# Five pairs of value pieces as one moving operand of 512 columns, one PSUM bank for each token block

## The chip, the cores and the metric

The kernel runs on one core of one Trainium2 chip. The metric is the device time of one execution in microseconds (us); lower is better. The engines of a core have queues of their own and meet only at semaphores: TensorE (PE in the profile, PEld its weight loads), VectorE (DVE), ScalarE (ACT), GpSimd (POOL) and the queue of SyncE (SP), which issues nearly all DMA transfers.

## The reference, cut to what matters

256 tokens of width 1024 pass through three layers, in float32. The parts that matter here are three places at which tokens are projected to values, and their neighbours:

```
# layer 2, stick-breaking attention, 16 heads of 64
hn = rmsnorm(x, odd_norm)
q, k, v = split(hn @ odd_w_in, 3)                 # 1024 -> 3 x 1024
x = x + stick_breaking_attention(q, k, v) @ odd_w_out
# layer 3, mixer
proj = rmsnorm(x, g_mix) @ w_in                   # q_g k_g (256), v_g r_g (512), a_lr (16), q_m k_m v_m (512), z_g z_m (1024)
o_g = rmsnorm(gla_chunked(q_g, k_g, v_g, log_a)) * silu(r_g)
merged = sigmoid(z_g) * (o_g @ w_proj_gla) + sigmoid(z_m) * (moba(q_m, k_m, v_m) @ w_proj_moba)
x = x + merged @ w_out
# memory attention: keys and values of 256 memory rows
k, v = split(mem_n @ w_ckv, 2)                    # 1024 -> 2 x 512
x = x + softmax_attention(rmsnorm(x, g_cross) @ w_cq, k, v) @ w_co
# then 32 experts, two for each token, and a last norm
x = x + hier_moe(rmsnorm(x, g_moe))
```

Around them stand two dense gated layers (`ffn0`, `ffn1`, width 2816). The weights of all experts are read, 201 MB of the 343 MB that the kernel moves.

## The kernel before, in words

The kernel is written by hand, one instruction stream for each engine, in one order for all stages. Tokens are kept as 8 tiles of 128 features by 256 tokens.

**Pieces.** Weights come in pieces of 128 x 2048 floats (1.05 MB). A piece number `k` counts in the order `STREAM`; its raw copy lies in slab `k % 6` of a ring (`RING = 6`). SP loads piece `k` when piece `k - 6` has been used, which the semaphore `piece_used` counts.

**Split pieces.** From `ffn0` on, a product of floats is made of three passes of single-pass matmuls: both operands are split in a rounded high half and the rest. ACT rounds the raw slab into one of four slabs `piece_hi` (`piece_hi_part`, line 875; it waits for the load and until the split piece four before has been used). DVE subtracts (`piece_lo_part`, line 2240), writes the rest over the raw slab and counts the semaphore `split`. PE waits for `split` in `split_piece`. `three_passes` (lines 1448 to 1450) issues high x high, high x rest, rest x high. The tokens have the same two halves, `HT_hi` and `HT_lo` (for the memory rows `HTm_hi` and `HTm_lo`).

**Releases.** `owe()` notes that a piece is done, and `pay_piece` adds the notes of all pieces done so far to `piece_used` at the first matmul of the next tile. What waits for `piece_used` is ACT's rounding of the piece four later, SP's load of the piece six later and, near the end, SP's loads of expert weights: `put` loads slab 4 when `mem_v` 0 has been used, slabs 5, 10 and 11 when `mem_v` 1 has.

**Tiles.** Results go to PSUM banks, four of them in turn, in the order `TILE_PLAN`; `open_tile` waits until the tile four before has been emptied (ACT or DVE, as the plan says).

**The five sites.** `token_major_split(name, 2)` multiplies two pieces of 256 output columns one after the other, with the tokens as the stationary operand (128 x 128) and the piece as the moving one (256 columns): for each piece two token blocks, 8 feature tiles, three passes, 48 matmuls. A bank then holds both token blocks of one piece. The sites are `odd_v0` and `odd_v1` (values of the two halves of the heads in layer 2), `g_v` and `g_r` (values and gates of the mixer) and `mem_v`. PE's order around them:

- `odd_q0`, `odd_k0`, scores of `sb0`, **`odd_v0`**, `odd_q1`, `odd_k1`, transposes of the probabilities (`turn_probs`, line 1592), weighted values (lines 1605, 1606), scores of `sb1`, **`odd_v1`**, half of `odd_out`, transposes, weighted values, the rest of `odd_out`. Between scores and transposes ACT (lines 1058 to 1078) and DVE (lines 2555 to 2560) turn scores into probabilities in two parts of four heads.
- after `ffn1`: the pair `g_q`, `g_k`, then `spread_roots(4)` (line 1331, which spreads the reciprocal roots of the norm over all rows), **`g_v`**, **`g_r`**, `g_alr`, `m_q` 0, `g_a`, `m_q` 1, `m_k` and so on.
- `mem_k`, `c_q`, scores, **`mem_v`**, transposes of the probabilities (line 1919), weighted values, `c_out`, the router, the experts.

DVE's order at `g_v` is written out by hand:

```
            piece_lo_part("g_v", 0)
            keep_roots(4)
            by_root("g_q", 0, g_q, 0.125)
            piece_lo_part("g_v", 1)
            by_root("g_k", 0, g_k)
            o.mark(ve.memset(g_att, 0.0))
            for name, i in (("g_r", 0), ("g_r", 1), ("m_q", 0)):
                piece_lo_part(name, i)
            b = full_tile(ve, "g_alr", 0)
```

`keep_roots` (line 2144) waits for `spread_roots` and copies its result; `by_root` (line 2593) empties a tile with these roots. The line after the block empties `g_alr` (line 2605), and `m_q` 1, `m_k` 0 and `m_k` 1 are subtracted behind it. ACT's order there is: round `g_v` 1, `g_r` 0, `g_r` 1; then four times empty a tile (`g_v` 0, `g_v` 1, `g_r` 0, `g_r` 1) and round a later piece (`m_q` 0, `m_q` 1, `m_k` 0, `m_k` 1).

**The experts.** 8 teams of 4 experts, with weights loaded straight from SP's queue into slabs that come free. The first team's pieces are loaded during the last stages before; the loads of the second wait for buffers that the first team's matmuls free.

Of the kernel before, what the change touches and what calls it, by code (L numbers as in the profile page):

```python
# [11 lines left out]
ALU = mybir.AluOpType  # L12
ACT = mybir.ActivationFunctionType
AX = mybir.AxisListType

P = 128
T = 256
D = 1024
KT = D // P
# [21 lines left out]
RING = 6  # L41
HI_SLABS = 4
PIECE = 2048
# [27 lines left out]
FIRST_PIECE = {}  # L71
# [98 lines left out]
def build(nc, a, out):  # L170
    with ExitStack() as ctx:
# [3 lines left out]
        def sb_over(name, shape, first, floats):  # L175

            return nc.alloc_sbuf_tensor_at(name, shape, F32R, offset=first + 4 * floats)
# [121 lines left out]

        alr_hi, alr_lo = (sb_over(f"alr_{part}", [P, KT, 16], fixed_byte, 128 * i) for i, part in enumerate(("hi", "lo")))  # L300
        piece_hi = sb_over("piece_hi", [P, HI_SLABS, PIECE], ring_byte, PIECE * (SLABS - HI_SLABS))
        piece_lo = [sb_over(f"piece_lo{i}", [P, PIECE], ring_byte, PIECE * i) for i in range(RING)]
        HT_GAP = (HT_byte - ring_byte) // 4 - PIECE * RING
        HT_both = sb_over("HT_both", [P, 2, HT_GAP], ring_byte, PIECE * RING)
        HT_hi, HT_lo = (HT_both[:, part, 0:KT * T].rearrange("p (k t) -> p k t", k=KT) for part in range(2))
# [124 lines left out]
        def full_tile(eng, name, i):  # L430
            eng.wait_ge(bank_full, full_count(name, i))
            return bank(name, i)
# [368 lines left out]
        def _(act):  # L801
# [251 lines left out]
            for half in range(2):  # L1053
                name = f"sb{half}"
                four = lambda v, part: v[:, 4 * part:4 * part + 4, :]
                for part in range(2):
                    act.wait_ge(sb_scored, 2 * half + part + 1)
                    o.done(act.activation(four(A1, part), four(S1, part), ACT.Abs))
                    o.done(act.activation(four(A1, part), four(A1, part), ACT.Exp, scale=-1.0))
                for part in range(2):  # L1060
                    act.activation(four(A1, part), four(A1, part), ACT.Ln, bias=one[:, 0:1]).then_inc(sb_soft, 1)
                if half == 0:
                    piece_hi_part("odd_k1", 0)
                b = full_tile(act, f"odd_v{half}", 1)
                act.wait_ge(normed, 6)
                for tb in range(2):
                    ins = act.activation(ov[:, tb, 512 * half + 256:512 * half + 512], b[:, tb * 256:tb * 256 + 256],
                                         ACT.Copy, scale=ms[:, 22 + tb:23 + tb])
                ins.then_inc(emptied["a"], 1)
                if half == 0:  # L1070
                    piece_hi_part("odd_k1", 1)
                    piece_hi_part("odd_v1", 0)
                else:
                    for n in (2, 3):
                        piece_hi_part("odd_out", n)
                for part in range(2):
                    act.wait_ge(sb_left, 2 * half + part + 1)
                    act.activation(four(S1, part), four(S1, part), ACT.Exp).then_inc(sb_expd, 1)
                if half == 0:
                    piece_hi_part("odd_v1", 1)  # L1080
                pt_odd(name, A1, 384)
                for i in range(2):
                    out_hi_part(name + "_o", i, 4 * half + 2 * i)
                if half == 0:
                    for n in (0, 1):
                        piece_hi_part("odd_out", n)
# [23 lines left out]
            piece_hi_part("g_r", 1)  # L1110
            for name, dst, later in (("g_v", g_v, "m_q"), ("g_r", g_r, "m_k")):
                for i in range(2):
                    empty_scaled(name, i, dst)
                    piece_hi_part(later, i)
            wait_emptied(act, "g_r", 1)
            act.activation(at(14336, 2, 512), g_r, ACT.Sigmoid).then_inc(r_sig, 1)
# [75 lines left out]
            empty("c_q", 1, c_q[:, 2:4, :], 2)  # L1192
            piece_hi_part("c_out", 0)
            softmax_exp("c", S3, 4, ((0, T), (T, 2 * T)), scale=float(P) ** -0.5).then_inc(expd, 1)
            empty("mem_v", 1, c_v[:, :, 256:512], 2)
            pt_odd("c", PT3, 512, 4)
            piece_hi_part("c_out", 1)
            for i in range(2):
# [74 lines left out]
        def _(pe):  # L1273
# [217 lines left out]
            def feature_major_split(name, count, hi=HT_hi, lo=HT_lo, first=0, after=None):  # L1491

                for i in range(first, first + count):
# [11 lines left out]
                    ins.then_inc(bank_full, 1)  # L1505
                    owe()

            def token_major_split(name, count, hi=HT_hi, lo=HT_lo, first=0):

                for i in range(first, first + count):  # L1510
                    wh, wl = split_piece(FIRST_PIECE[name] + i, KT)
                    b = open_tile(pe, name, i)
                    for tb in range(2):
                        t = slice(tb * P, (tb + 1) * P)
                        for kt in range(KT):
                            ins = three_passes(b[:, tb * 256:(tb + 1) * 256], (hi[:, kt, t], lo[:, kt, t]),
                                               (wh[:, kt, :], wl[:, kt, :]), kt == 0, kt == KT - 1)
                            if tb == kt == 0:
                                pay_piece(ins)
                    ins.then_inc(bank_full, 1)  # L1520
                    owe()
# [245 lines left out]
            for half in range(2):  # L1767
                name = f"sb{half}"
                for part in range(2):
                    wait_emptied(pe, f"odd_q{half}", part)  # L1770
                    wait_emptied(pe, f"odd_k{half}", part)
                    scores(name, lambda h: oq[64 * (h % 2):64 * (h % 2) + 64, 4 * half + h // 2, :],
                           lambda h: ok[64 * (h % 2):64 * (h % 2) + 64, 4 * half + h // 2, :],
                           range(4 * part, 4 * part + 4))

                token_major_split(f"odd_v{half}", 2)
                if half == 0:
                    feature_major_split("odd_q1", 2)
                    feature_major_split("odd_k1", 2)
                else:  # L1780
                    output_part_split("odd_out", range(2), 0, 0, 3, MT_hi, odd_lo_of)
                for part in range(2):
                    turn_probs(name, S1, (sb_expd, 2 * half + part + 1), range(4 * part, 4 * part + 4))
                wait_all_emptied(pe, f"odd_v{half}")
                weighted_values(name, A1, lambda h, kb: ov[:, kb, 512 * half + 64 * h:512 * half + 64 * h + 64])
# [3 lines left out]
            norm(4, wait=False, closes="ffn1")  # L1789
            feature_major_pair(4, (("g_q", 0), ("g_k", 0)))  # L1790
            spread_roots(4)
            token_major_split("g_v", 2)
            token_major_split("g_r", 2)
            b = open_tile(pe, "g_alr", 0)
            for kt in range(KT):
                ins = three_passes(b[0:16, 0:T], (alr_hi[:, kt, :], alr_lo[:, kt, :]),
# [106 lines left out]
            for h in range(MEM_HEADS):  # L1903
# [6 lines left out]
                    if h == tb == 0:  # L1910
                        pay_piece(ins)
                ins.then_inc(bank_full, 1)
            token_major_split("mem_v", 2, HTm_hi, HTm_lo)
            pe.wait_ge(probs, 2)
            for h in range(MEM_HEADS):
                b = open_tile(pe, "c_pt", h)
# [194 lines left out]
        def _(ve):  # L2111
# [425 lines left out]
            for half in range(2):  # L2537
# [7 lines left out]
                else:  # L2545
                    for n in (0, 1):
                        piece_lo_part("odd_out", n)
                b = full_tile(ve, f"odd_v{half}", 0).rearrange("p (a c) -> p a c", a=2)
                ve.tensor_tensor(ov[:, :, 512 * half:512 * half + 256], b,
                                 ms[:, 22:24].unsqueeze(2).to_broadcast([P, 2, 256]), ALU.mult).then_inc(emptied["v"], 1)  # L2550

                for part in range(2):
                    S, A, R = (flat(v[:, 4 * part:4 * part + 4, :]) for v in (S1, A1, R1))
# [220 lines left out]
            wait_emptied(ve, "c_s", 3)  # L2774
            spans = ((0, T), (T, 2 * T))
            maxima(S3, 4, spans, scale=float(P) ** -0.5)
            empty("mem_v", 0, c_v[:, :, 0:256], 2)
            piece_lo_part("c_out", 0)
            normalise(S3, 4, spans, 2)
            pt_even("c", PT3, 512, 4)  # L2780
# [192 lines left out]
```

## Time and profile before

| | |
|---|---|
| median of 3 runs | 1299.41 us (1299.08 to 1301.24) |
| profiled execution: from the first to the last instruction | 1298.8 us |
| PE busy | 1136.3 us (87%) |
| DVE busy | 690.4 us (53%) |
| ACT busy | 463.9 us (36%) |
| mean granted clock of TensorE | 0.938 of full speed |
| moved by DMA | 343.48 MB, mean 264 GB/s |

The profiled execution has its span as its time, 0.6 us under the median of the runs. Times of rows count from the start of that span. Line numbers are those of the kernel before. PE's rows overlap, since matmuls are pipelined: the step from one start to the next is what a matmul takes of the engine, not its own duration.

### The profile page before, as it was taken

The numbers are of one execution on the slowest core, as the hardware profiler recorded it, in microseconds if no ns is written. First come the engines' busy times: TensorE is split into PE (matmuls) and PEld (weight loads), VectorE is DVE, ScalarE is ACT, GpSimd is POOL, SyncE is SP. The second block draws the span as 40 slices with busy tenths as digits, with TensorE's granted clock in tenths as the row PEclk, the third lists the DMA queues.
The fourth block names the chain that finished last, engine by engine and source line by source line (L and its number), as shares of the span: only waits on it lengthen the run. The fifth ranks groups of instructions, "written<-read, shape, count | busy, mean of one in ns | idle before, by whom it ended". The sixth has DMA issues, their size and how long they took to land.

```text
span 1298.8 us, 18670 instructions
## 1 busy us (share of the span) xinstructions
PE 1136.3 (87%) x7742; PEld 876.6 (67%) x7742; DVE 690.4 (53%) x976; ACT 463.9 (36%) x618; POOL 47.4 (4%) x101
## 2 busy tenths in 40 slices
PE   9999999999999999999999999999647556656656
PEld 8978888888998888888999999974213122222212
DVE  7966777778788687777477687642011010101022
ACT  6574433335766443334454545431010010101011
POOL 6410000000000000000000000001000000000000
PEclk9999999999999999999999999989788787778788
DMA  8434455554534365556653566899999999999996
GB/s 259 153 109 140 163 195 195 194 194 162 162 130 158 120 217 180 180 184 202 226 163 98 195 219 232 317 405 430 430 431 430 431 430 431 431 432 429 432 428 261
DMA packets 129373, 343.48 MB, mean 264 GB/s; under 512 B 10642, under 2 KB 99876, under 8 KB 115476
## 3 DMA queue, kind: packets, MB, share of 16 engines
q1 hardware_dynamic: 127516, 337.83, 68.0%
q0 software_dynamic: 1536, 4.33, 1.0%
q8 instruction: 54, 0.88, 0.3%
q10 hardware_dynamic: 248, 0.28, 0.1%
q14 instruction: 19, 0.16, 0.0%
HBM read 341.36 MB, written 2.62 MB: 265 GB/s over the span
## 4 chain that ended last, share of the span: by engine, by line
PE 68%; DMA 21%; DVE 5%; ACT 3%; issue 1%; SPq 1%; ACTq 0%; DVEq 0%
PE ps L1546 12%; PE ps L1448 10%; PE ps L1450 10%; PE ps L1449 10%; DMA arena<-in_w_exp_up_dram 8%; DMA arena<-in_w_exp_down_dram 7%; DMA arena<-in_w_exp_gate_dram 6%; PE ps L2027 6%; PE ps L1548 6%; PE ps L2057 3%; PE ps L1345 1%; PE ps L1360 1%; DVE piece_lo L2240 1%; SPq L631 1%; PE ps L1315 1%
## 5 line engine op out<-in xcount | busy, mean ns | idle before, releaser
L2240 DVE TENSOR_TENSOR piece_lo<-ring,piece_hi 128x2048 fp32r<-128x2048 f32 x118 | 266.6, 2285 | 24.1 <-ACT piece_hi L875 23.6
L875 ACT ACTIVATE piece_hi<-ring 128x2048 fp32r<-128x2048 f32 x118 | 223.3, 1914 | 125.0 <-PE ps L1450 74.5
L2027 PE MATMUL ps<-ring,arena 128*32 128x512 f32 x768 | 141.0, 712 | 103.7 <-DMA arena<-in_w_exp_up_dram 35.1
L1546 PE MATMUL ps<-HT_both,piece_hi 128*128 128x512 f32 x640 | 226.9, 399 | 0.0
L1548 PE MATMUL ps<-HT_both,piece_lo 128*128 128x256 f32 x640 | 179.7, 281 | 0.0
L2027 PEld LDWEIGHTS ps<-ring,arena 128*32 128x32 f32 x768 | 37.4, 128 | 198.7 <-issue 198.1
L1546 PEld LDWEIGHTS ps<-HT_both,piece_hi 128*128 128x128 f32 x640 | 120.3, 188 | 29.6
L1548 PEld LDWEIGHTS ps<-HT_both,piece_lo 128*128 128x128 f32 x640 | 120.9, 189 | 0.7
L1448 PE MATMUL ps<-HT_both,piece_hi 128*128 128x256 f32 x368 | 104.8, 285 | 0.0
L1449 PE MATMUL ps<-HT_both,piece_hi 128*128 128x256 f32 x368 | 104.1, 283 | 0.0
L1450 PE MATMUL ps<-HT_both,piece_lo 128*128 128x256 f32 x368 | 104.1, 283 | 0.0
L2057 PE MATMUL ps<-ring,arena 128*32 128x512 f32 x320 | 58.7, 721 | 37.4 <-DMA ring<-in_w_exp_down_dram 18.4
L2899 DVE SCALAR_TENSOR_TENSOR arena<-ps,sm,arena 128x512 f32<-128x512 f32 x8 | 6.0, 751 | 129.1 <-PE ps L2027 129.1
L1448 PEld LDWEIGHTS ps<-HT_both,piece_hi 128*128 128x128 f32 x368 | 70.6, 192 | 1.2 <-issue 1.1
L2902 DVE COPY arena<-ps 128x512 f32<-128x512 f32 x8 | 5.5, 692 | 123.9 <-PE ps L2057 123.5
L1448 PE MATMUL ps<-piece_hi,HB_hi 128*128 128x512 f32 x176 | 69.4, 394 | 1.7 <-DVE HB_lo L2279 1.7
L1449 PEld LDWEIGHTS ps<-HT_both,piece_hi 128*128 128x128 f32 x368 | 70.6, 192 | 0.0
L1450 PEld LDWEIGHTS ps<-HT_both,piece_lo 128*128 128x128 f32 x368 | 70.6, 192 | 0.0
L1450 PE MATMUL ps<-piece_hi,HB_lo 128*128 128x512 f32 x176 | 68.8, 391 | 0.0
L1449 PE MATMUL ps<-piece_lo,HB_hi 128*128 128x512 f32 x176 | 68.6, 390 | 0.0
L2027 PE MATMUL ps<-arena 128*32 128x512 f32 x232 | 67.1, 726 | 0.0
L2057 PEld LDWEIGHTS ps<-ring,arena 128*32 128x32 f32 x320 | 16.0, 130 | 74.7 <-issue 74.7
(492 smaller groups left out, 2097.3 us busy)
## 6 DMA issues: line engine op xcount, KB each, us to landing
ring<-in_w_exp_gate_dram SPq DMA_DIRECT2D x22, 2048.0 KB, 18.5
ring<-in_w_exp_up_dram SPq DMA_DIRECT2D x20, 2048.0 KB, 19.4
ring<-in_w_exp_down_dram SPq DMA_DIRECT2D x18, 2048.0 KB, 18.8
ring<-in_ffn_w_gate_dram SPq DMA_DIRECT2D x22, 1024.0 KB, 5.2
ring<-in_ffn_w_up_dram SPq DMA_DIRECT2D x22, 1024.0 KB, 5.1
ring<-in_ffn_w_down_dram SPq DMA_DIRECT2D x22, 1024.0 KB, 7.0
ring<-in_w_in_dram SPq DMA_DIRECT2D x20, 1024.0 KB, 5.1
arena<-in_w_exp_up_dram SPq DMA_DIRECT2D x8, 2048.0 KB, 23.9
```

Source lines behind the costliest of these rows:

```text
L631: sp.dma_start(pairs[side][e].rearrange("p (k c) -> p k c", k=src.shape[1]), src)\
L875: act.activation(piece_hi[:, h % HI_SLABS, :], ring[:, k % RING, :], ACT.Copy).then_inc(hi_made, 1)
L1315: ins = pe.transpose(banks[kt // 2][:, c:c + P], (X if raw else XN)[:, tb, kt * P:(kt + 1) * P], ident[:, :])
L1345: ins = pe.matmul(b[:, f * T:(f + 1) * T], w[:, kt, (2 * half + f) * P:(2 * half + f + 1) * P], src[:, kt, :], start=(kt == 0), stop=(kt = ...
L1448: pe.matmul(out, sh, mh, start=start, stop=False, skip_group_check=True)
L1449: pe.matmul(out, sh, ml, start=False, stop=False, skip_group_check=True)
L1450: return pe.matmul(out, sl, mh, start=False, stop=stop, skip_group_check=True)
L1546: pe.matmul(b, hi[:, kt, c], HT_both[:, :, kt * T:(kt + 1) * T], start=kt == 0, stop=False, skip_group_check=True)
L1548: ins = pe.matmul(b[:, 1, :], lo[:, kt, c], HT_hi[:, kt, :], start=False, stop=kt == KT - 1, skip_group_check=True)
L2027: ins = pe.matmul(ps[own, 2 + up, :], mGT[:, kt, own], w[e][:, k4 if team0 else kt, :], start=(kt == 0), stop=(kt == KT - 1))
L2057: ins = pe.matmul(ps[own, 4 + c, :], mHT[:, 2 * half + f, own], w[e][:, f, c * 512:(c + 1) * 512], start=(half == f == 0), stop=(half == f ...
L2240: ve.tensor_tensor(piece_lo[k % RING][:, :], ring[:, k % RING, :], piece_hi[:, h % HI_SLABS, :].bitcast(F32), ALU.subtract).then_inc(split, 1)
```

## The change

Two pieces of a site are multiplied together. The low slabs become views of one tensor `ring_lo`, so that the two low halves, like the two high halves in `piece_hi`, are one operand of two runs of 256 columns; where the second piece lies in slab 0 (the ring has wrapped) the step between the runs goes backwards. A matmul has 512 moving columns, and a bank holds one token block with all 512 columns of values instead of both blocks of 256 columns. PE waits for the second piece before its first matmul, and both pieces are released after the last. ACT and DVE empty a bank with one scale for each row in one instruction; the tile plan stays as it is.

```
-        piece_lo = [sb_over(f"piece_lo{i}", [P, PIECE], ring_byte, PIECE * i) for i in range(RING)]
+        ring_lo = sb_over("ring_lo", [P, RING, PIECE], ring_byte, 0)
+        piece_lo = [ring_lo[:, i, :] for i in range(RING)]
...
-                for tb in range(2):
-                    ins = act.activation(ov[:, tb, 512 * half + 256:512 * half + 512], b[:, tb * 256:tb * 256 + 256],
-                                         ACT.Copy, scale=ms[:, 22 + tb:23 + tb])
-                ins.then_inc(emptied["a"], 1)
+                act.activation(ov[:, 1, 512 * half:512 * half + 512], b, ACT.Copy, scale=ms[:, 23:24]).then_inc(emptied["a"], 1)
...
-                    empty_scaled(name, i, dst)
+                    act.activation(dst[:, i, :], full_tile(act, name, i), ACT.Copy, scale=ms[:, 26 + i:27 + i])\
+                        .then_inc(emptied["a"], 1)
...
-            empty("mem_v", 1, c_v[:, :, 256:512], 2)
+            empty("mem_v", 1, c_v[:, 1, :])
...
+            def token_major_pair(name, hi=HT_hi, lo=HT_lo):
+
+                k = FIRST_PIECE[name]
+                pe.wait_ge(split, SPLIT_NO[k + 1] + 1)
+                both = lambda v, n, of: v[:, n:n + 2, :] if n + 1 < of else v[:, n::-n, :]
+                wh = both(piece_hi, SPLIT_NO[k] % HI_SLABS, HI_SLABS)
+                wl = both(ring_lo, k % RING, RING)
+                for tb in range(2):
+                    b = open_tile(pe, name, tb).rearrange("p (a c) -> p a c", a=2)
+                    t = slice(tb * P, (tb + 1) * P)
+                    for kt in range(KT):
+                        c = slice(256 * kt, 256 * kt + 256)
+                        ins = three_passes(b, (hi[:, kt, t], lo[:, kt, t]), (wh[:, :, c], wl[:, :, c]), kt == 0, kt == KT - 1)
+                        if tb == kt == 0:
+                            pay_piece(ins)
+                    ins.then_inc(bank_full, 1)
+                owe(2)
...
-                token_major_split(f"odd_v{half}", 2)
+                token_major_pair(f"odd_v{half}")
...
-            token_major_split("g_v", 2)
-            token_major_split("g_r", 2)
+            token_major_pair("g_v")
+            token_major_pair("g_r")
...
-            token_major_split("mem_v", 2, HTm_hi, HTm_lo)
+            token_major_pair("mem_v", HTm_hi, HTm_lo)
...
-                b = full_tile(ve, f"odd_v{half}", 0).rearrange("p (a c) -> p a c", a=2)
-                ve.tensor_tensor(ov[:, :, 512 * half:512 * half + 256], b,
-                                 ms[:, 22:24].unsqueeze(2).to_broadcast([P, 2, 256]), ALU.mult).then_inc(emptied["v"], 1)
+                ve.tensor_scalar(ov[:, 0, 512 * half:512 * half + 512], full_tile(ve, f"odd_v{half}", 0), ms[:, 22:23], None,
+                                 ALU.mult).then_inc(emptied["v"], 1)
...
-            empty("mem_v", 0, c_v[:, :, 0:256], 2)
+            empty("mem_v", 0, c_v[:, 0, :])
```

## Rows read from the trace of the kernel before

**Rows 1.** The page's rates in 40 slices of 32.5 us, GB/s moved by DMA.

```profile
GB/s 259 153 109 140 163 195 195 194 194 162 162 130 158 120 217 180 180 184 202 226 163 98 195 219 232 317 405 430 430 431 430 431 430 431 431 432 429 432 428 261
```

**Rows 2.** The chain of waits in order of time: start, us, what.

```profile
897.47 17.20 DMA arena<-in_w_exp_up_dram
```

**Rows 3.** Timeline of PE in `odd_v0`: start, us, engine, line, operands, count.

```profile
333.13 0.29 PE L1450 MATMUL ps<-piece_hi,HT_both 128*128 128x256 f32 x1
...
344.29 0.28 PE L1450 MATMUL ps<-piece_hi,HT_both 128*128 128x256 f32 x1
```

**Rows 4.** Timeline of PE in a unit of `ffn0`: gate and up, then down.

```profile
149.88 0.40 PE L1546 MATMUL ps<-HT_both,piece_hi 128*128 128x512 f32 x1
...
156.24 0.40 PE L1546 MATMUL ps<-HT_both,piece_hi 128*128 128x512 f32 x1
...
157.30 0.40 PE L1448 MATMUL ps<-piece_hi,HB_hi 128*128 128x512 f32 x1
...
161.41 0.39 PE L1448 MATMUL ps<-piece_hi,HB_hi 128*128 128x512 f32 x1
```

**Rows 5.** Timeline of DVE and of ACT around `odd_v0`.

```profile
319.25 4.49 DVE L2240 TENSOR_TENSOR piece_lo<-ring,piece_hi 128x2048 fp32r<-128x2048 f32 x2
...
358.56 1.49 ACT L1078 ACTIVATE arena<-arena 128x1536 f32<-128x1536 f32 x1 [3.05 <-DVE arena L2560]
```

**Rows 6.** Timeline behind `odd_v1`; in brackets the idle time before and its releaser.

```profile
400.47 1.48 ACT L1078 ACTIVATE arena<-arena 128x1536 f32<-128x1536 f32 x1 [3.96 <-DVE arena L2560]
...
402.01 1.58 PE L1592 MATMUL ps<-ident,arena 128*128 128x128 f32 x12 [0.57 <-ACT arena L1078]
```

**Rows 7.** Timeline at the start of `g_v`, PE's first matmul and DVE.

```profile
620.83 0.36 PE L1448 MATMUL ps<-piece_hi,HT_both 128*128 128x256 f32 x1
...
621.11 0.42 DVE L2144 COPY arena<-ps 128x256 f32<-128x256 f32 x1 [3.35 <-PE ps L1331]
...
621.57 0.69 DVE L2593 SCALAR_TENSOR_TENSOR arena<-ps,arena 128x512 f32<-128x512 f32 x1
622.18 2.28 DVE L2240 TENSOR_TENSOR piece_lo<-ring,piece_hi 128x2048 fp32r<-128x2048 f32 x1
```

**Rows 8.** Timeline of DVE and ACT during `g_v` and `g_r`.

```profile
626.05 6.63 DVE L2240 TENSOR_TENSOR piece_lo<-ring,piece_hi 128x2048 fp32r<-128x2048 f32 x3
...
639.11 1.91 ACT L875 ACTIVATE piece_hi<-ring 128x2048 fp32r<-128x2048 f32 x1
...
646.86 0.41 DVE L2605 TENSOR_TENSOR arena<-ps,arena 16x256 f32<-16x256 f32 x1 [14.19 <-PE ps L1450]
```

**Rows 9.** Timeline at the end of `mem_v`, DVE's normalisation and PE's transposes.

```profile
833.15 2.36 DVE L2216 TENSOR_TENSOR arena<-arena,sm 128x1024 f32<-128x1024 f32 x2
...
835.67 1.91 PE L1919 MATMUL ps<-ident,arena 128*128 128x128 f32 x16
```

**Rows 10.** Stretches of 2 us: busy us of five engines (instructions), clock, DMA share, GB/s.

```profile
828.00:830.00 2.00, 2.00 (x19) 2.00 (x18) 0.00 (x0) 2.00 (x9) 0.00 (x0) 1.00 0.06 21
...
836.00:838.00 2.00, 2.00 (x18) 1.95 (x17) 1.38 (x2) 1.45 (x3) 0.00 (x0) 1.00 0.57 123
...
872.00:874.00 2.00, 2.00 (x18) 2.00 (x19) 0.01 (x1) 0.00 (x0) 0.00 (x0) 1.00 0.74 164
874.00:876.00 2.00, 2.00 (x22) 1.08 (x24) 1.84 (x6) 1.38 (x3) 0.00 (x0) 1.00 0.88 352
```

**Rows 11.** The same view in the experts' part; the first busy time is PE's.

```profile
908.00:912.00 4.00, 0.24 (x4) 0.00 (x0) 0.75 (x1) 0.69 (x1) 0.00 (x0) 1.00 0.99 426
912.00:916.00 4.00, 1.19 (x8) 0.46 (x12) 0.00 (x0) 0.00 (x0) 0.00 (x0) 0.51 1.01 434
916.00:920.00 4.00, 4.00 (x28) 1.08 (x24) 0.00 (x0) 0.00 (x0) 0.00 (x0) 0.63 1.01 434
...
1080.00:1082.00 2.00, 0.56 (x8) 0.00 (x0) 0.64 (x1) 0.69 (x1) 0.00 (x0) 1.00 1.01 434
1082.00:1084.00 2.00, 0.00 (x0) 0.00 (x0) 0.11 (x1) 0.00 (x0) 0.00 (x0) 0.69 1.01 434
```

## The prediction, made before the change was run

> **What bounds the kernel now.** I read four views of the profile. First the page's rates in 40 slices: from about 840 us the DMA moves 430 GB/s to the end, and before that it is far from full, so the span has a TensorE part and a DMA part [rows 1]. Second the chain of waits: a piece of the late part is a landing of expert weights with a matmul group behind it [rows 2]. All five sites of the change lie in or at the edge of the first part, so the question at each is whether PE, the DVE, ACT or a slab ends last there. Third the timeline of each site, engine by engine. Fourth the DMA rate in 2 us steps where the two parts meet. The end moves by what PE is late or early when the two parts meet, plus what the DMA stream itself loses there.
>
> **What a pair of matmuls costs.** A token-major piece is 48 matmuls of 256 columns. In `odd_v0` the third one starts at 333.13 and the last of the 96 at 344.29: 93 steps, 120.0 ns each [rows 3]. Two pieces are 96 x 0.120 = 11.52 us. The change issues 48 matmuls of 512 columns. The nearest rows bound them: six down-projection triples with one contiguous run of 512 columns step (161.41 - 157.30) / 18 = 228 ns; in the gate loop the moving operand is two runs of 256 with a gap, as it will be here, and 18 periods of one 512 and one 256 take 6.36 us, so 353 - 120 = 233 ns [rows 4]. So a pair costs 10.96 to 11.20 us and a site gains 0.32 to 0.56 us; no row decides between them, since the new loop has the passes of the one and the operand of the other, and I take 231 ns, 11.09 us, 0.43 us. The halved weight loads are inside these steps already.
>
> The rows show a fixed cost of about 13 ns over the 106.7 ns that 256 columns take at 2.4 GHz. The Trainium skill (TensorE: Matmul & The Clock Gate, the section on why the measured gap is 56 ns) gives about 2.5 ns per matmul at full clock; by that a site would gain 48 x 2.5 ns = 0.12 us, an estimate from that page, and the sum below would be +3.8 us. The sum does not use it.
>
> **What the new wait costs, site by site.** `token_major_pair` waits, before its first matmul, for the low half of its *second* piece. What matters is when the DVE has made that.
>
> `odd_v0`: its halves are made by 319.25 + 4.49 = 323.74, nine us before PE comes. The gain passes on: PE goes through `odd_q1` and `odd_k1` (four tiles of 5.76 us from 344.41) into the probability transposes at 367.45, whose exponentials ended at 358.56 + 1.49 = 360.05 [rows 5]. -0.43 us.
>
> `odd_v1`: PE leaves the output matmuls earlier, but the second half of the transposes waits for ACT's exponential at 400.47, which itself waited 3.96 us for the DVE, and PE already idles 0.57 us there [rows 6]. That chain starts from scores made before `odd_v1`. 0 us.
>
> `g_v`: here the second half is late. The DVE makes it only after `keep_roots`, which PE releases by `spread_roots`, just ahead of `g_v` on PE, and after the evacuation of `g_q`: 621.11, 621.57, then the subtraction from 622.18 to 624.46 [rows 7]. Today PE starts on the first piece at 620.83 and has 5.8 us of work before it needs the second. With the pair it starts at 624.46 + 0.06 = 624.52. The stall is 3.7 us, and nothing covers it: PE is in order, and `g_r`, `g_alr` and `m_q` stand behind. +3.7 - 0.43 us.
>
> `g_r`: its halves are the first two of the three subtractions that start at 626.05, so ready by 630.6 [rows 8]; PE comes at 624.52 + 11.09 = 635.6. -0.43 us. But both pairs release their first piece about 5 us later within the pair. ACT's rounding of `m_k` 0, at 639.11 today, waits for `g_r` 0 and moves to about 646.8; behind it on ACT stand the evacuation of `g_r` 1, `m_k` 1 and a sigmoid. The DVE does not want `m_k` 0 before it has emptied `g_alr` (646.86 today, 2.4 us later then) and subtracted `m_q` 1 [rows 8], so that costs nothing. The load into `g_v` 0's slab, issued at 636, has ten us.
>
> `mem_v`: both halves are long ready. PE ends at 835.67 - 0.43 = 835.24. Then it needs the softmax from the DVE, whose run of evacuation, subtraction and normalisation ends at 833.15 + 2.36 = 835.51 [rows 9]; it starts with bank 0, which is full after 24 x 0.231 = 5.54 us instead of 5.76, so it ends at 835.29 and PE goes on at 835.35: -0.32 us. The slabs are another matter. SP's queue loads a 1.05 MB expert piece as soon as `mem_v` 0 is free, at about 830. That load uses an idle DMA: 21 GB/s in 828 to 830 us, and again only 123 in 836 to 838 [rows 10]. With the pair both pieces are freed together at about 835.7, so this load joins the saturated stretch: 1.05 MB / 430 GB/s = 2.44 us more work in it, begun 0.32 us earlier, so 2.12 us late. At 872 to 876 the stream has a gap, since SP issues the second team's weights only when PE has freed a buffer; it misses (266 + 78) GB/s x 2 us = 0.69 MB, 1.6 us [rows 10]. The gap takes that much, and +0.5 us remains in the stream, which then runs full. The bounds: -0.3 us if the load costs nothing and only PE's gain counts, +1.4 us if the gap is measured by the share column (0.26 + 0.12, times 2 us, 0.76 us).
>
> The evacuations: ACT's two activations of 256 columns become one of 512, and the DVE's stay one; both have idle time before them, so 0.
>
> **Sum.** -0.43 + 0 + 3.7 - 0.43 - 0.43 = +2.4 us for PE up to `mem_v`, and +0.5 for the stream: +2.9 us. With 228 ns it is +2.5, with 233 ns +3.3; the bounds of the slab's load stretch that to +1.7 and +4.2. The profiled span of 1298.8 us stands 0.6 us under the median of the runs, 1299.41: 1302.3 us.
>
> **The rivals.**
> *The clock falls in the stall.* PE would idle from 621.1 to 624.52, 3.4 us, after 200 us at the upper level of 2.4 GHz. In the late part the granted clock fell to 1.2 GHz in pauses: in one, PE stopped at 908.24 and the clock was 1.00 until 912; in another it stopped at 1080.56 and 1.24 us of the window 1082 to 1084 were at the lower level, so it fell 2.2 us after the stop [rows 11]. The 3.4 us lie between the two. PE then goes on at half speed for a while: in the first of them it works 1.19 us of 912 to 916, so it resumes at 914.81, and 2.96 us of 916 to 920 are still at the lower level [rows 11]: 4.2 us at half speed, 2 us lost. Total +4.9 us, 1304.3. For it: a fall after 2.2 us has been seen. Against it: after the stop at 908.24 the clock stood longer than this pause lasts. The Trainium skill (TensorE: Matmul & The Clock Gate, the section on why this matters for your kernels) warns of idle gaps between bursts of matmuls; the late part agrees, at the numbers just given.
>
> *No stall at `g_v`* (the other side). The DVE would have to finish `g_v` 1 before 620.83, that is, place its 2.28 us in the 3.35 us in which it idled before 621.11 [rows 7]. In the code as written the subtraction stands behind `keep_roots`, so it can only happen if a step that I read as ordered is not. Then the sum is 2.9 - 3.7 = -0.8 us: 1298.6. It turns at a stall under 0.8 us.
>
> *The two-slab operand brings nothing.* The wrapped pairs step backwards from slab 5 to slab 0, which no row shows. At two times 120 ns a matmul the gains vanish: 3.7 + 0.8 = +4.5 us, 1303.9.
>
> **How the numbers follow.** The forecast has a chance of 0.60, the clock 0.22, no stall 0.10, no gain 0.08. The forecast's own range is +1.7 to +4.2, 1301.1 to 1303.6. The whole range goes down from there by the scatter of the runs under their median (0.33 us), and up to the clock's +4.9 with the load's upper bound (+0.9): 1300.8 to 1305.2; it leaves out the missing stall. A measurement of this kernel tells about 0.2% (2.6 us) from no change, and the forecast lies right at that: of its 0.60 I give 0.41 to slower and 0.19 to no change; the clock and the missing gain are slower (0.28, with 0.02 of no change), the missing stall is no change (0.06) or faster (0.04).
>
> **What would show it.** A PE pause of about 3.5 us ahead of `g_v`, put down to the DVE's subtraction; 48 matmuls per pair stepping 228 to 233 ns in five places; PE's pause before the second transposes of `sb1` grown by 0.4 us; the DMA near zero from 828 to 837 us and no dip near 874; the later PE stages 2.4 us late. I am wrong if PE's first pair matmul in `g_v` follows `spread_roots` at once, if the clock drops there, or if the stream after 876 is more than 1.5 us later than PE.

## The result: 0.42% slower, past the top of the range

| kernel | median | runs | ratio to before, 95% interval |
|---|---|---|---|
| before | 1300.59 us (1299.08 to 1301.28) | 5 | |
| changed | 1306.02 us (1303.88 to 1307.77) | 5 | 1.0042 [1.0032, 1.0053] |
| changed, measured again (after_b) | 1306.16 us (1303.93 to 1307.72) | 5 | 1.0041 [1.0026, 1.0057] |

A sixth run of after_b, in a slower state of the chip, took 1486.6 us and is left out of its row.

The sign was forecast, the size was not: +5.4 us against +2.9, and 1306.02 lies 0.8 us above the range. The profiled execution took 1306.02 us with a span of 1304.0 us, 5.2 us more than the span before.

Where the 5.2 us arise is read from PE's timeline in the changed kernel (start, us, engine, line, operands, count; in brackets the idle time before and its releaser).

```profile
333.84 0.39 PE L1449 MATMUL ps<-piece_hi,HT_both 128*128 128x512 f32 x1
...
344.05 0.39 PE L1449 MATMUL ps<-piece_hi,HT_both 128*128 128x512 f32 x1
344.28 0.28 PE L1447 MATMUL ps<-HT_both,piece_hi 128*128 128x256 f32 x1
...
401.88 1.58 PE L1609 MATMUL ps<-ident,arena 128*128 128x128 f32 x12 [1.20 <-ACT arena L1076]
...
624.39 0.80 PE L1447 MATMUL ps<-piece_hi,HT_both 128*128 128x512 f32 x1 [3.44 <-DVE ring_lo L2257]
624.99 0.63 PE L1448 MATMUL ps<-ring_lo,HT_both 128*128 128x512 f32 x1
...
629.68 0.59 PE L1447 MATMUL ps<-piece_hi,HT_both 128*128 128x512 f32 x1
630.10 0.40 PE L1448 MATMUL ps<-ring_lo,HT_both 128*128 128x512 f32 x1
630.34 0.40 PE L1449 MATMUL ps<-piece_hi,HT_both 128*128 128x512 f32 x1
...
648.97 0.28 PE L1447 MATMUL ps<-HT_both,alr_hi 128*16 128x256 f32 x1
...
840.44 1.94 PE L1936 MATMUL ps<-ident,arena 128*128 128x128 f32 x16
...
1272.03 1.07 PE L2044 MATMUL ps<-ring,arena 128*32 128x512 f32 x2 [7.68 <-DMA arena<-in_w_exp_up_dram]
1283.08 3.64 PE L2074 MATMUL ps<-ring,arena 128*32 128x512 f32 x32 [0.73 <-issue]
```

In `odd_v0` the third to the 48th matmul stand 10.21 us apart, 227 ns a step, against 120.0 ns for half the columns [rows 3]. Behind `odd_v1` the idle time in front of the transposes is 1.20 us where it was 0.57 [rows 6]. Ahead of `g_v` PE now stands for 3.44 us, put down to the DVE's subtraction [rows 7]. And then comes what the sum did not have: from 624.99 to 629.68 the matmuls step 0.43 us, and only from 630.10 on 0.23. The `alr` matmuls behind `g_r` start at 648.97, at 643.94 before: +5.03 us. The kernel before at that place and at its last landing of expert weights:

```profile
643.94 0.28 PE L1448 MATMUL ps<-HT_both,alr_hi 128*16 128x256 f32 x1
...
1266.32 1.07 PE L2027 MATMUL ps<-ring,arena 128*32 128x512 f32 x2 [8.88 <-DMA arena<-in_w_exp_up_dram]
```

The DVE at that place, in the changed kernel: the order is that of before, and the third row ends at 624.34, which is what PE waits for.

```profile
620.99 0.42 DVE L2161 COPY arena<-ps 128x256 f32<-128x256 f32 x1 [3.34 <-PE ps L1330]
621.45 0.69 DVE L2609 SCALAR_TENSOR_TENSOR arena<-ps,arena 128x512 f32<-128x512 f32 x1
622.06 2.28 DVE L2257 TENSOR_TENSOR ring_lo<-ring,piece_hi 128x2048 fp32r<-128x2048 f32 x1
```

Stretches of the changed kernel (length, busy us of PE, PEld, DVE, ACT, POOL with instructions, granted clock, DMA share, GB/s).

```profile
620.00:624.00 4.00, 0.95 (x9) 0.76 (x7) 2.98 (x3) 1.91 (x1) 0.00 (x0) 0.91 1.02 336
624.00:628.00 4.00, 3.60 (x9) 2.83 (x10) 3.84 (x4) 0.00 (x0) 0.00 (x0) 0.50 0.50 178
628.00:632.00 4.00, 4.00 (x15) 3.16 (x14) 2.35 (x2) 0.00 (x0) 0.00 (x0) 0.74 0.00 0
...
836.00:838.00 2.00, 2.00 (x11) 1.65 (x10) 1.97 (x3) 0.87 (x4) 0.00 (x0) 1.00 0.00 0
...
872.00:874.00 2.00, 1.39 (x14) 0.68 (x16) 0.63 (x4) 1.14 (x4) 0.00 (x0) 1.00 1.01 426
874.00:876.00 2.00, 2.00 (x24) 0.77 (x20) 0.00 (x0) 0.00 (x0) 0.00 (x0) 1.00 1.01 426
```

The clock falls inside the pause (0.91 of the window 620 to 624), is 0.50, that is 1.2 GHz, through 624 to 628, and is back at 2.4 GHz by about 630. The two other rows are those of the slab: no traffic at 836 where 123 GB/s ran before, and 426 GB/s at 872 where the dip was [rows 10].

### The profile page after: what moved, and what is told of

Same layout as the page of the kernel before. It is cut to its first block, busy times and chain, and to the rows that moved or that the text cites. A ratio compares the mean times of both kernels' runs of the same rounds, so it can differ in the third digit from the quotient of the medians.

```text
span 1304.0 us, 18179 instructions
## 1 busy us (share of the span) xinstructions
PE 1136.2 (87%) x7502; PEld 865.6 (66%) x7502; DVE 690.5 (53%) x976; ACT 463.5 (36%) x612; POOL 47.4 (4%) x101
## 4 chain that ended last, share of the span: by engine, by line
PE 69%; DMA 21%; DVE 5%; ACT 2%; issue 1%; SPq 1%; DVEq 0%; POOL 0%; POOLq 0%; ACTq 0%
PE ps L1563 12%; PE ps L1447 10%; PE ps L1449 10%; PE ps L1448 10%; DMA arena<-in_w_exp_up_dram 8%; DMA arena<-in_w_exp_gate_dram 7%; DMA arena<-in_w_exp_down_dram 6%; PE ps L2044 6%; PE ps L1565 6%; PE ps L2074 3%; DVE ring_lo L2257 1%; PE ps L1344 1%; PE ps L1359 1%; PE ps L1314 1%; SPq L632 1%
## 5 line engine op out<-in xcount | busy, mean ns | idle before, releaser
L2257 DVE TENSOR_TENSOR ring_lo<-ring,piece_hi 128x2048 fp32r<-128x2048 f32 x118 | 266.7, 2285 | 34.8 <-ACT piece_hi L876 34.3
L1565 PE MATMUL ps<-HT_both,ring_lo 128*128 128x256 f32 x640 | 179.7, 281 | 0.0
L1565 PEld LDWEIGHTS ps<-HT_both,ring_lo 128*128 128x128 f32 x640 | 120.9, 189 | 0.7
L1449 PE MATMUL ps<-HT_both,ring_lo 128*128 128x256 f32 x368 | 104.1, 283 | 0.0
L1449 PEld LDWEIGHTS ps<-HT_both,ring_lo 128*128 128x128 f32 x368 | 70.6, 192 | 0.0
L1448 PE MATMUL ps<-ring_lo,HB_hi 128*128 128x512 f32 x176 | 68.6, 390 | 0.0
```

Of the source, the lines that this page charges most:

```text
L1448: pe.matmul(out, sh, ml, start=False, stop=False, skip_group_check=True)
L1449: return pe.matmul(out, sl, mh, start=False, stop=stop, skip_group_check=True)
L1565: ins = pe.matmul(b[:, 1, :], lo[:, kt, c], HT_hi[:, kt, :], start=False, stop=kt == KT - 1, skip_group_check=True)
L2257: ve.tensor_tensor(piece_lo[k % RING][:, :], ring[:, k % RING, :], piece_hi[:, h % HI_SLABS, :].bitcast(F32), ALU.subtract).then_inc(split, 1)
```

## The experiments

The kernel before, timed beside them on the same chip, had medians of 1300.31 us (the first four experiments) and 1300.37 us (the second four); of the last four there is one execution each, beside one of the kernel before of 1299.60 us.

Executions differ by some tenths of a us from their first stages on, so all positions below are differences from the kernel before with the shift taken off that stood already at 600.39, the `piece_hi,HB_hi` matmul of `ffn1` (its gains in `odd_v0` go with that). "alr" is the first matmul on `alr_hi`, "820" a matmul just before `mem_v`, "last landing" the matmul at 1266.32 in the kernel before that waits for the last expert `up` weights, "tail" the time from there to the end of the span.

Part of that shift is the clock. In eight of the fourteen profiles it fell at 77 us, ahead of the first place that the change touches, and in the other six, the kernel before among them, it did not. The changed kernel and the kernel before:

```profile
78.00:80.00 2.00, 2.00 (x6) 1.64 (x5) 1.74 (x11) 1.90 (x10) 0.00 (x0) 0.50 0.47 177
```

```profile
78.00:80.00 2.00, 2.00 (x11) 1.77 (x10) 1.75 (x12) 1.90 (x10) 0.00 (x0) 1.00 0.48 180
```

| kernel | PE pause at `g_v` | alr | 820 | last landing | tail | span |
|---|---|---|---|---|---|---|
| before | none | 0 | 0 | 0 | 32.48 | 1298.8 |
| changed | 3.44 | +5.15 | +5.20 | +5.83 | 31.97 | 1304.0 |
| after_b | 3.44 | +5.08 | +5.15 | +5.77 | 32.04 | 1304.2 |
| after_c | 3.44 | +4.10 | +4.19 | +4.92 | 32.11 | 1302.9 |
| after_d | 3.44 | +4.98 | +5.05 | +5.82 | 31.95 | 1304.3 |
| e5_mem_split | 3.44 | +2.51 | +2.58 | +1.07 | 32.43 | 1299.2 |
| e10_longer | 4.04 | +5.42 | +5.51 | +6.19 | 31.97 | 1304.6 |
| e9_half_fill | 1.77 | +4.08 | +4.15 | +4.70 | 32.15 | 1302.6 |
| e1_fill | filled | +2.50 | +2.60 | +3.52 | 32.07 | 1301.4 |
| e7_fill_b | filled | +2.51 | +2.57 | +3.07 | 34.97 | 1304.6 |
| e2_order | none | -1.25 | -1.18 | -0.47 | 34.94 | 1300.0 |
| e3_gv_split | none | -0.61 | -0.54 | -0.04 | 32.91 | 1299.7 |
| e4_order_mem | none | -1.24 | -1.15 | -1.56 | 32.30 | 1297.2 |
| e8_mem_only | none | 0.00 | 0.00 | +0.50 | 32.60 | 1300.0 |

**e1_fill and e7_fill_b: the pause without the idleness.** In the pair function, for `g_v`, ahead of the wait for the second piece:

```diff
+                if name == "g_v":
+                    fh, fl = split_piece(k, KT)
+                    fb = open_tile(pe, name, 0)
+                    for j in range(30):
+                        pe.matmul(fb[:, 0:256], hi[:, j % KT, 0:P], fh[:, j % KT, :], start=True, stop=True, skip_group_check=True)
                 pe.wait_ge(split, SPLIT_NO[k + 1] + 1)
```

> The changed kernel, but while PE waits for the low half of g_v's second piece it runs 30 throw-away matmuls of 256 columns (30 x 0.12 = 3.6 us) into the bank that the pair then overwrites. The wait for the DVE stays; only the idleness goes. Theory A (the clock fell because PE was idle for 3.4 us): the granted clock stays 1.00 from 620 to 632, the first pair matmuls step 0.229 us in place of 0.427, PE reaches the alr matmuls 2.7 us earlier than in the changed kernel (646.3 against 648.97), and the time is about 2.7 us below the changed kernel's: 0.2% above the kernel before. Theory B (the clock falls at this place for another reason, for example the 512-column matmuls out of two slabs): steps of 0.427 us until about 630 all the same, alr at 649, 0.4% above the kernel before.

> The kernel of e1_fill again, beside the changed kernel on the same chip: in its first profile the clock stayed up and the alr matmuls were 2.65 us better placed than in the changed kernel, but the medians did not differ (1306.29 and 1306.02). Theory A (the clock in the pause costs 2.7 us of the time): a median 2 to 3 us below after_b. Rival (what PE wins at g_v is lost again before the end): the medians within 0.7 us, with a DMA stream that ends equally late in both profiles.

Stretches of e1_fill, columns as above:

```profile
620.00:624.00 4.00, 4.00 (x35) 3.94 (x34) 3.37 (x4) 1.92 (x1) 0.00 (x0) 1.00 1.07 369
624.00:628.00 4.00, 4.00 (x19) 3.30 (x18) 3.84 (x4) 0.00 (x0) 0.00 (x0) 1.00 0.35 125
```

The pair's matmuls start no earlier, but the clock stays at 1.00 in both profiles and alr stands at +2.50 and +2.51 where the changed kernel has +5.15: the fall alone is 2.6 us, and it hangs on PE standing still, not on the 512-column matmuls, which here run at full clock at once. So far theory A. The medians did not follow: 1306.29 us for e1_fill (ratio 1.0037 [1.0024, 1.0050]) and 1306.39 us for e7_fill_b (1.0043 [1.0030, 1.0056]). That is the rival of e7_fill_b by its median, though not by its reason, since the last landing comes at +3.07 against +5.77 in after_b. The two profiles show one place where the gain can go. Rows of PE in e7_fill_b, then in e1_fill, the last landing and the first `down` group behind it:

```profile
1269.63 1.07 PE L2049 MATMUL ps<-ring,arena 128*32 128x512 f32 x2 [8.05 <-DMA arena<-in_w_exp_up_dram]
1281.96 5.34 PE L2079 MATMUL ps<-ring,arena 128*32 128x512 f32 x32 [0.73 <-issue]
```

```profile
1269.33 1.07 PE L2049 MATMUL ps<-ring,arena 128*32 128x512 f32 x2 [7.59 <-DMA arena<-in_w_exp_up_dram]
1280.46 3.64 PE L2079 MATMUL ps<-ring,arena 128*32 128x512 f32 x32 [0.73 <-issue]
```

It is the same kernel twice, and the landings are 0.3 us apart. From there to the `down` group it is 12.33 us in one and 11.13 in the other, and the group itself takes 5.34 us and 3.64: together the 2.9 us between the tails of 34.97 and 32.07. In e7_fill_b the clock is down a second time there (0.57 in 1282 to 1286), in e1_fill it is 1.00 from 1280 to 1284. So the tail's 2.9 us came in one execution of this kernel and not in the other, and they are as large as the effect under test. The runs of e1_fill have spans of 1301.2, 1301.4, 1304.3, 1304.8 and 1304.9 us, two groups 3 us apart, as the two tails would give; only the profiled ones were seen in a trace. That the fall costs 2.6 us of PE's time, and that the last landing comes earlier without it, is shown; that the median moves by it is not, since both medians without the fall are as high as the changed kernel's.

**after_b, after_c, after_d: the changed kernel again.** No edit.

> The changed kernel itself once more, for its time beside e7_fill_b on the same chip. Theory A: as first measured, a pause of 3.4 us ahead of g_v, a granted clock of 0.50 from 624 to 628, and 0.4% above the kernel before. A rival, that the fall of the clock was an accident of one profile: the pause without the fall, steps of 0.23 us from the first pair matmul on, and 0.2% above.

> The changed kernel, one more look at the pause. Theory A (whether the clock falls in 3.44 us is settled anew in each execution): either the fall, alr 5.1 us after the kernel before, or none, 2.5 us. A rival (in the changed kernel it always falls; in the one kernel where it did not, something else differed): the fall.

> The changed kernel, a second more look at the pause, with the same two outcomes as after_c: 5.1 us with the fall of the clock, 2.5 us without. If all four profiles of the changed kernel show it, the execution without the fall is the exception; if one or both of these show none, the forecast's own path, a pause alone, is one of two real outcomes.

The pause is 3.44 us in all four profiles of the changed kernel, and the fall is there in all four, but not with one length. Stretches of after_c:

```profile
620.00:624.00 4.00, 0.62 (x6) 0.43 (x4) 3.31 (x4) 1.91 (x1) 0.00 (x0) 1.00 1.05 361
624.00:628.00 4.00, 3.94 (x12) 3.11 (x13) 3.84 (x5) 0.00 (x0) 0.00 (x0) 0.65 0.41 144
628.00:632.00 4.00, 4.00 (x18) 3.27 (x17) 2.02 (x1) 0.53 (x1) 0.00 (x0) 0.92 0.00 0
```

Here PE takes up work at 2.4 GHz, the clock falls 1 us later, when PE is busy again, and some eight steps are at half speed instead of thirteen: +4.10 at alr. after_b, with the fall as in the first profile, has the changed kernel's time once more. Neither expectation for after_c had this middle outcome. after_d had the fall in full, +4.98. With four falls in four, the rival of after_c, that the clock always falls in the changed kernel, stands for this kernel by itself; against it speak the differing lengths and e5_mem_split below.

**e5_mem_split: `mem_v` alone back to two pieces.**

```diff
-            token_major_pair("mem_v", HTm_hi, HTm_lo)
+            token_major_split("mem_v", 2, HTm_hi, HTm_lo)
```

and its two evacuations as before.

> The changed kernel with mem_v alone taken back to two single pieces. Theory A: the pause and the fall at g_v stay, PE is 5.1 us late at mem_v, the first expert load runs in the idle stretch again and the dip near 876 is back; the end 0.1 to 0.9 us below the changed kernel, so 0.35% above the kernel before. Rival (the slab matters more than the pause): less than 0.2% above.

Up to 820 us this is the changed kernel, and it gave what the changed kernel never did: the pause and no fall. PE's timeline and the stretches of e5_mem_split:

```profile
623.89 0.50 PE L1447 MATMUL ps<-piece_hi,HT_both 128*128 128x512 f32 x1 [3.44 <-DVE ring_lo L2257]
624.23 0.40 PE L1448 MATMUL ps<-ring_lo,HT_both 128*128 128x512 f32 x1
```

```profile
624.00:628.00 4.00, 4.00 (x18) 3.27 (x19) 3.84 (x4) 0.00 (x0) 0.00 (x0) 1.00 0.35 122
...
862.00:864.00 2.00, 0.96 (x9) 0.72 (x7) 1.73 (x13) 0.00 (x0) 0.00 (x0) 1.00 1.02 430
...
872.00:874.00 2.00, 2.00 (x21) 1.90 (x18) 0.00 (x0) 0.00 (x0) 0.00 (x0) 1.00 1.01 422
```

alr is at +2.51, which is the forecast's own path. The end then comes better than the forecast: +2.58 at 820 shrinks to +1.07 at the last landing. The dip at 872, which theory A wanted back, is absent. In the kernel before the clock is at 0.50 in the router's part, as its row of 860 to 862 shows:

```profile
860.00:862.00 2.00, 2.00 (x11) 2.00 (x10) 1.76 (x15) 0.00 (x0) 0.00 (x0) 0.50 1.00 422
```

In e5_mem_split it stays up there, PE is 1.6 us less late at 864.04 than at 850.10, and the DMA's next issue, which waits for PE, finds no gap. In the three profiles with single pieces at `mem_v` the two go together: fall and dip in the kernel before and in e4_order_mem, neither here. So the dip that the forecast filled seems to be the mark of a fall of the clock, which an execution has or has not; no run set that fall by itself. Two profiles with the pair at `mem_v` have no fall there either (e3_gv_split and e7_fill_b, clock 1.00 from 856 to 870). From 820 to the last landing they lose 0.50 us each, where e5_mem_split gains 1.51. Without the fall, then, the pair's slab costs 2.0 us, near the 2.12 us that the forecast had for the load before it took off the dip. These are single executions. The median is 1302.91 us, ratio 1.0023 [1.0013, 1.0033]: below the changed kernel by more than the 0.1 to 0.9 us expected, above the rival's 0.2%. Its twelve runs spread from 1301.0 to 1306.3 us, as falls that come and go would give.

**e9_half_fill and e10_longer: a shorter and a longer pause.** In the first the loop of e1_fill runs 14 times; in the second:

```diff
-            piece_lo_part("g_v", 1)
             by_root("g_k", 0, g_k)
+            piece_lo_part("g_v", 1)
```

> The changed kernel with 14 throw-away matmuls of 256 columns (1.7 us) in the wait ahead of g_v, so that PE stands still for 1.8 us in place of 3.44. So far the clock fell in two profiles of the 3.44 us pause and not in a third. Theory A (the idleness decides, and 3.44 us is close to where it turns): clock 1.00 from 620 to 632, alr 2.3 to 2.7 us after the kernel before at equal places of the 600 us mark. Rival (any pause here has an even chance): the fall again, 5.1 us.

> The changed kernel with the DVE emptying g_k before it subtracts g_v's second piece, so that PE's pause grows from 3.44 to about 4.05 us. Theory A: the clock falls, at the latest in the last microsecond of the pause, and alr comes 5.5 to 5.9 us after the kernel before, that is the 0.6 us more of waiting and no less at half speed than before. Rival (even chance): no fall, 3.1 us.

PE's timeline in e9_half_fill, the stretch of the same kernel, and PE's timeline in e10_longer:

```profile
623.93 0.50 PE L1447 MATMUL ps<-piece_hi,HT_both 128*128 128x512 f32 x1 [1.77 <-DVE ring_lo L2262]
```

```profile
624.00:628.00 4.00, 4.00 (x12) 3.11 (x13) 3.84 (x4) 0.00 (x0) 0.00 (x0) 0.62 0.41 144
```

```profile
625.23 0.79 PE L1447 MATMUL ps<-piece_hi,HT_both 128*128 128x512 f32 x1 [4.04 <-DVE ring_lo L2257]
```

The longer pause brings the fall and +5.42, just under the 5.5 to 5.9 expected. The shorter one missed: 1.77 us of standing still were followed by a fall too, 1 us after PE went on, and cost 1.6 us at half speed (+4.08). With one execution each, no more can be said than that a pause of that length isn't safe.

**e2_order: no pause.** The DVE makes both halves first.

```diff
             piece_lo_part("g_v", 0)
+            piece_lo_part("g_v", 1)
             keep_roots(4)
             by_root("g_q", 0, g_q, 0.125)
-            piece_lo_part("g_v", 1)
```

> The changed kernel, but the DVE subtracts g_v's second piece right behind the first, before it copies the roots and empties g_q. Theory A (the whole loss is the DVE's order and the clock that falls in the wait for it): no PE pause ahead of g_v, no fall of the clock, alr at 648.97 - 3.7 - 2.7 = 642.6, that is 1.3 us before the 643.94 of the kernel before; the expert load into mem_v's first slab still joins the full DMA stream, which gives about 0.8 us back; the end 0.5 to 1 us below the kernel before (ratio 0.9993). Theory B (the pair loses at this place for another reason): alr no earlier than 646, time 0.2 to 0.4% above. Theory C (the DVE's new order only moves the wait to g_q's bank or to the roots): the pause stands a few us later on PE, and the time is 0.1 to 0.3% above.

The DVE and PE in e2_order: the subtraction stands in the DVE's idle time, and PE's first pair matmul follows the matmuls of `spread_roots` (619.66) at once.

```profile
616.88 2.28 DVE L2257 TENSOR_TENSOR ring_lo<-ring,piece_hi 128x2048 fp32r<-128x2048 f32 x1
620.31 0.42 DVE L2161 COPY arena<-ps 128x256 f32<-128x256 f32 x1 [1.15 <-PE ps L1330]
```

```profile
620.03 0.47 PE L1447 MATMUL ps<-piece_hi,HT_both 128*128 128x512 f32 x1
```

alr is at -1.25: stall and fall are gone, what is left is the two pairs' gain, 0.62 us each. The median is 1299.84 us, ratio 1.0000 [0.9991, 1.0009], within the 0.5 to 1 us expected below by what the interval can tell. Theories B and C fall: nothing of the loss comes back elsewhere.

**e3_gv_split: `g_v` alone back to two pieces.**

```diff
-            token_major_pair("g_v")
+            token_major_split("g_v", 2)
```

> The changed kernel with g_v alone taken back to two single pieces; the other four pairs stay. Theory A: no pause and no fall of the clock at g_v; alr 0.6 us before the kernel before (one pair's gain in g_r) plus the 0.1 of the odd stage; the end within 0.5 us of the kernel before. A rival in which the other pairs cost the time (later releases of their slabs, ACT's roundings behind the 512-column evacuations): still 0.2 to 0.4% above.

alr at -0.61 is one pair's gain, as expected; the last landing is at -0.04. The time is higher than expected, 1302.43 us, 1.0014 [1.0005, 1.0023]; the profiled execution, 1301.44 us, is one of the quicker ones, so its trace does not hold the cause. Long tails would give it; that wasn't seen. The expected 0.5 us is missed, and the interval reaches into the rival's 0.2 to 0.4%. In the trace the kernel is not behind at the last landing, so the source of the median's loss stays open.

**e4_order_mem: e2_order with `mem_v` in single pieces.** Both edits above together.

> The kernel of e2_order with mem_v taken back to two single pieces, so that its first slab is free after the first piece again. Theory A: alr 1.3 us before the kernel before, as in e2_order; the DMA loads 1 MB in 828 to 838 again and has a gap at 870 to 876 again; the end 1.3 us below the kernel before, 0.4 to 0.8 below e2_order (ratio 0.9990). Rival (the moved slab load costs nothing): e4_order_mem 0.3 us above e2_order, by the lost gain at mem_v.

1297.10 us, ratio 0.9975 [0.9965, 0.9984]: better than both kernels, and by 2.7 us better than e2_order, more than expected. The stretches of e4_order_mem show the slab's load and the dip in their old places:

```profile
830.00:832.00 2.00, 2.00 (x19) 2.00 (x18) 2.00 (x2) 0.77 (x4) 0.00 (x0) 1.00 0.80 172
...
872.00:874.00 2.00, 2.00 (x20) 1.46 (x23) 1.32 (x5) 0.68 (x3) 0.00 (x0) 1.00 0.76 266
```

The two profiles are 3.7 us apart in span at equal shift: 1.1 us at the last landing (-1.56 and -0.47) and 2.6 in the tails. Only the first is `mem_v`'s.

**e8_mem_only: the pair at `mem_v` alone.** The other four sites as before.

> The kernel before with the pair at mem_v alone. Theory A (the pair holds the first slab back, so 1 MB more is loaded in the full stream): PE 0.3 us earlier at the transposes behind mem_v, the DMA near zero from 828 to 837, no dip at 870 to 876, and the stream ends 0.5 to 1.0 us later than in the kernel before; ratio 1.0004 to 1.0008. Rival (the load is hidden anyway): 0.3 us earlier throughout.

Stretches of e8_mem_only:

```profile
830.00:832.00 2.00, 2.00 (x10) 1.69 (x9) 1.57 (x2) 2.00 (x9) 0.00 (x0) 1.00 0.00 0
...
872.00:874.00 2.00, 1.17 (x12) 1.08 (x10) 1.35 (x5) 0.72 (x3) 0.00 (x0) 1.00 1.04 438
```

No traffic at 830, no dip at 872, the last landing at +0.50: theory A. The time, 1301.43 us, 1.0006 [0.9997, 1.0015], agrees and can't tell it from no change.

## Why the prediction was wrong, step by step

**The step that failed** is that PE goes on at full speed behind the stall: the sum had no term for a fall of the clock there, which the prediction kept as a rival. It had two rows for a pause of PE, a fall after 2.2 us and a clock that still stood after longer [rows 11], and gave the fall 0.22. Behind the same 3.44 us it came in four profiles out of five; three times it cost 2.5 to 2.65 us, once 1.6, and the fifth, e5_mem_split, had none. That is the way from the +2.58 at 820 of e5_mem_split, which followed the forecast's path (its terms make +2.84 from 600 to 820), to the +5.20 of the changed kernel. The rival's price, 2.0 us, was near and its total of +4.9 us nearer the truth than the forecast's +2.9. The Trainium skill (TensorE: Matmul & The Clock Gate, the section on what is actually happening) says of a kernel's start that the number of matmuls at the lower clock differs from run to run of one kernel; these traces show the like in the middle of one, with none, about eight and about thirteen behind one and the same pause. One bracket of two rows was no ground for odds under a quarter. This account is that of the profiled executions: for the medians it stays unconfirmed, as the kernels with the pause filled have no fall at `g_v` and medians of 1306.29 and 1306.39 us all the same.

**The stall itself** was right in place, cause and size: forecast at 624.52 behind the DVE's subtraction, +3.7 us; PE started at 624.39 after 3.44 us. e2_order shows the cause: one line of the DVE moved removes it all.

**The pair's gain** was mis-sized, 0.43 us against 0.60 in `odd_v0` (PE 0.47 us behind the kernel before at its start, 0.13 ahead at 344.28) and 0.59 in `g_v` and `g_r` (21.94 us for both in e5_mem_split, 23.11 before, halved). The down-projection's 228 ns was the right neighbour, the gate loop's 233 the wrong one; the two-slab operand costs nothing, wrapped or not. By the Trainium skill's fixed cost per matmul (TensorE: Matmul & The Clock Gate, the section on why the measured gap is 56 ns) a site would have gained 0.12 us, an estimate; the measurement decides, and it is five times that.

**`odd_v0` kept its gain, `odd_v1` lost its own**: PE was 0.73 us ahead at 388.33 and 0.13 at 401.88, since the exponential behind the DVE ends last there; right.

**The releases of `g_r`** cost nothing, as said: ACT's rounding of `m_k` 0 moved to 649.58, and +5.15 at alr is +5.20 at 820.

**`mem_v`**: PE's gain, 0.31 us (+5.08 to +4.77), was forecast at 0.32; the slab's load left +0.63 us at the last landing, forecast +0.5, and +0.50 in e8_mem_only. What the forecast did not see is that the dip it counted as cover was absent in e5_mem_split, where the clock stayed up in the router's part.

**The base** was 1.4 us low. The sum was set on the median of three runs, 0.6 us above the profiled span. The runs lie 1.7 to 2.2 us above their own spans (the profiled one 1306.02 against 1304.0), so the profile's 1298.8 stood for about 1300.8. With it the forecast would have been 1303.7, still 2.3 us short; in the profiled execution the fall of the clock is what is missing.

**Why the best kernel is better**: e4_order_mem keeps the three gains that PE can use (`odd_v0`, `g_v`, `g_r`) and pays neither for the DVE's order nor for the slab. What separates its five runs with spans near 1295 us from the four near 1297, one of which was profiled, stays open.

## What to carry to other kernels

Fusing two steps moves the deadline of the later operand to the start of the earlier: look at who makes that operand and what stands ahead of it in its engine's order, and move that line along with the fusion. Price a pause of PE in the middle of dense work as the pause plus a stretch at half clock, with odds for it, and remove the pause: work to keep PE busy in it held the clock here, but did not lower the median. A fused step also frees its inputs together, so the first transfer that would have used the earlier release has to be found a place.

## What the hardware showed unexpectedly

The granted clock is not a function of the program: the same pause of 3.44 us was followed by 0 (in e5_mem_split, with the same instructions up to there), 1.6 or 2.6 us lost at 1.2 GHz, a pause of 1.77 us by 1.6, and in two profiles the fall came only 1 us after PE had gone on. Among the seven profiles with a pause at `g_v`, the four in which the clock had also fallen at 77 us had the long fall there (the changed kernel, after_b, after_d, e10_longer); the other three had the short one or none (after_c, e9_half_fill, e5_mem_split). Why the two go together, no run shows.

The Trainium skill (TensorE: Matmul & The Clock Gate, the section on why this matters for your kernels) warns of idle gaps between bursts of matmuls; in these traces the clock fell behind gaps of 4.04, 3.44 and also 1.77 us, and once did not behind 3.44.

In the last part the clock gives tails of 31.95 to 32.91 us in twelve profiles and 34.94 and 34.97 in two, so that medians of five runs can differ by more than the edit under test, and where the time can't tell, the trace of each stage has to.
